# Transposes lagging their norm by three tiles and handed over between stages, and MLP squares made by VectorE from PSUM

## What was changed

In the norms of all streams that use `with_norm`, except the one of layer 1's MLP (i == 3), the transposes of a tile follow the norm of the third tile after it instead of the second. The transposes that end the MLP stream of a half of layer 0 are cut off (`hand_over`) and placed at the start of the next phase, each behind two units of that phase's MLP stream (`spread`, `work_beside`). The lead of phase 4's merge is 1.05 instead of 1.0. The up units of phases 3 and 4 that come before the phase's first index unit ("ix") are in SQUARE_V: VectorE makes their square as relu (SBUF) times the projection (PSUM), which equals the square of the relu, where GpSimd multiplied the relu by itself. Their PSUM bank comes free when VectorE is done, not when ScalarE is.

```diff
--- before.py
+++ after.py
@@ -127,13 +127,14 @@
 
 def with_norm(units, i, fed):
 
+    lag = 2 if i == 3 else 3
     out, wait = [], []
     for u in units:
         out.append(u)
         if u in fed:
             out.append(("n", i, fed[u]))
             wait.append(fed[u])
-            if len(wait) > 2:
+            if len(wait) > lag:
                 out.append(("nT", i, wait.pop(0)))
     return out + [("nT", i, t) for t in wait]
 
@@ -238,15 +239,41 @@
     return out + with_norm(last, 3, {("op", t, 1): t for t in tiles})
 
 
+def hand_over(units, n):
+
+    while units[-n - 1][0] == "nT":
+        n += 1
+    return units[:-n], units[-n:]
+
+
+def spread(late, work):
+
+    out = []
+    for u in late:
+        out += work[:2] + [u]
+        work = work[2:]
+    return out, work
+
+
+def work_beside(late, mlp, sparse, lead):
+    first, mlp = spread(late, mlp)
+    return first + merge(mlp, sparse, lead=lead)
+
+
+M00, T00 = hand_over(work_mlp(0, 0), 1)
+M01, T01 = hand_over(work_mlp(0, 1), 1)
 PHASES = [
     work_retention(),
     [("lro",)] + [("lm", 0, i) for i in range(4)] + work_ret_out(0),
-    merge(work_mlp(0, 0), work_ret_out(1) + work_tables() + [("wl", 0, c) for c in (3, 4, 2)]),
-    merge(work_mlp(0, 1), work_project(0) + work_attend(0) + [("wl", 1, c) for c in (3, 4, 2)], lead=1.1),
-    merge(work_mlp(1, 0), work_project(1) + work_attend(1)),
+    merge(M00, work_ret_out(1) + work_tables() + [("wl", 0, c) for c in (3, 4, 2)]),
+    work_beside(T00, M01, work_project(0) + work_attend(0) + [("wl", 1, c) for c in (3, 4, 2)], 1.1),
+    work_beside(T01, work_mlp(1, 0), work_project(1) + work_attend(1), 1.05),
     work_mlp(1, 1),
 ]
 ORDER = [u for phase in PHASES for u in phase]
+
+
+SQUARE_V = {u[1:] for phase in PHASES[3:5] for u in phase[:[v[0] for v in phase].index("ix")] if u[0] == "up"}
 
 
 RING_OF = {"v": "chunk", "g": "chunk", "s": "chunk", "st": "chunk", "o": "chunk", "qk": "qk", "oM": "out", "up": "mlp",
@@ -526,7 +553,12 @@
     wdnin = [mark("wdnin%d" % i, groups_m, 16) for i in range(2)]
     up_p = mark("up_p", [u[1:] for u in keys("up")])
     up_r = mark("up_r", [u[1:] for u in keys("up")])
-    up_q = mark("up_q", [u[1:] for u in keys("up")])
+    up_q = mark("up_q", [u[1:] for u in keys("up") if u[1:] not in SQUARE_V])
+    up_v = mark("up_v", [u[1:] for u in keys("up") if u[1:] in SQUARE_V])
+
+    def squared(u):
+        return (up_v if u in SQUARE_V else up_q).at(*u)
+
     dn_p = mark("dn_p", [u[1:] for u in keys("dn")])
     dn_a = mark("dn_a", [u[1:] for u in keys("dn")])
     xin = [mark("xin%d" % i, range(1, 4), 64) for i in range(2)]
@@ -756,6 +788,7 @@
                     pe.wait_ge(*tev.at(*BEFORE[f]))
                 else:
                     m = ix_c if kind == "ix" and HEADS[BEFORE[f][3]] == "AP" else emptied[kind]
+                    m = up_v if kind == "up" and BEFORE[f][1:] in SQUARE_V else m
                     pe.wait_ge(*m.at(*BEFORE[f][1:]))
             return pf[BANK[f]][:].bitcast(BF16) if RING_OF[f[0]] == "tp" else pf[BANK[f]]
 
@@ -876,7 +909,10 @@
                 if tl == 0:
                     pe.wait_ge(*wdnin[part].at(G))
                 if part == 0 and tl % 4 == 0:
-                    pe.wait_ge(*up_q.at(G, NJ - 1, tl // 4))
+                    for m in (up_q, up_v):
+                        made = [(G, j, tl // 4) for j in range(NJ) if (G, j, tl // 4) in m.value]
+                        if made:
+                            pe.wait_ge(*m.at(*made[-1]))
                 bank = fresh(u)
                 for j in range(NJ):
                     ins = pe.matmul(out=bank[:], lhsT=uT[:, j, tl * 128:(tl + 1) * 128], rhs=wdn[part][:, j, :],
@@ -1047,7 +1083,7 @@
                 n = ups[u[1:]]
                 act.wait_ge(*up_p.at(*u[1:]))
                 if n >= 2:
-                    act.wait_ge(*up_q.at(*up_list[n - 2]))
+                    act.wait_ge(*squared(up_list[n - 2]))
                 act.activation(out=rl[n % 2][:], in_=pf[BANK[u]][:], func=AF.Relu).then_inc(*up_r.up())
             elif kind == "dt" and u[2] == 7:
                 f = u[1]
@@ -1165,6 +1201,8 @@
                 act.activation(out=rden[:], in_=rden[:], func=AF.Exp, scale=-1.0).then_inc(*ev_r.up())
 
     def vector_program(dve):
+        ups = {u[1:]: i for i, u in enumerate(keys("up"))}
+
         def turns(names, a0, ki, kf, f, i):
 
             if i > 1:
@@ -1264,6 +1302,12 @@
                 dve.wait_ge(*om_p.at(t, half))
                 dve.wait_ge(*xain[t % 2].at(t))
                 dve.tensor_tensor(out=to, in0=to, in1=pf[BANK[u]][:], op=ALU.add).then_inc(*om_a.up())
+            elif kind == "up" and u[1:] in SQUARE_V:
+                _, G, j, tb = u
+                dve.wait_ge(*up_r.at(*u[1:]))
+                dve.wait_ge(*dn_p.at(G - 1, 1, tb * 4 + 3))
+                dve.tensor_tensor(out=uT[:, j, tb * 512:(tb + 1) * 512], in0=rl[ups[u[1:]] % 2][:],
+                                  in1=pf[BANK[u]][:], op=ALU.mult).then_inc(*up_v.up())
             elif kind == "dn":
                 _, G, part, tl = u
                 sl = slice(part * 512, (part + 1) * 512)
@@ -1499,7 +1543,7 @@
                     pool.dma_start(out=wdn[part - 2][:], in_=dram["mlp_w_down"][l][
                         g * FG:(g + 1) * FG, c0:c0 + 512].rearrange("(j p) n -> p j n", p=128)).then_inc(
                         *wdnin[part - 2].up())
-            elif kind == "up":
+            elif kind == "up" and u[1:] not in SQUARE_V:
                 _, G, j, tb = u
                 n = ups[u[1:]]
                 pool.wait_ge(*up_r.at(*u[1:]))
```

## The program it belongs to

```python
def rmsnorm(x, g):
    x32 = x.astype(jnp.float32)
    y = x32 * lax.rsqrt(jnp.mean(x32 * x32, axis=-1, keepdims=True) + EPS)
    return (y * g.astype(jnp.float32)).astype(x.dtype)

def sq_relu_mlp(h, w_up, w_down):          # 1024 -> 4096 -> 1024
    return jnp.square(jax.nn.relu(h @ w_up)) @ w_down

def reference(...):
    for i in range(DEPTH):                 # DEPTH = 2
        h = rmsnorm(x, attn_norm[i])
        if i % 2 == 0:
            x = x + retention(h, ...)
        else:
            x = x + sparse_attention(h, ...)   # q, k, v and indexer projected from h, then top-k attention
        h = rmsnorm(x, mlp_norm[i])
        x = x + sq_relu_mlp(h, mlp_w_up[i], mlp_w_down[i])
    return x
```

## Where the time went without the edit

| | |
|---|---|
| time, median of 3 runs | 2790.99 us (2789.95 to 2792.29) |
| profiled execution, own time | 2792.78 us |
| its span, slowest core (core 5) | 2791.2 us |
| spans of the 8 cores | 2777.4 to 2791.2 us |
| mean granted TensorE clock of that core | 0.892 |
| busy: TensorE matmul / VectorE / ScalarE / GpSimd | 2199.0 / 1108.4 / 1169.8 / 1069.9 us |

### Profiler output for the unedited kernel

How to read it: one execution, slowest core, us unless ns; L and a number is a source line. 1 busy time by engine, 2 the same in 40 slices (tenths; PEclk the granted TensorE clock), 3 DMA queues, 4 the chain that set the end, 5 groups by cost and what they waited for, 6 DMA issues and landing times.

```text
span 2791.2 us, 37612 instructions; the slowest of 8 cores (2777.4 to 2791.2 us)
## 1 busy us (share of the span) xinstructions
PE 2199.0 (79%) x10152; PEld 952.0 (34%) x10152; DVE 1108.4 (40%) x1998; ACT 1169.8 (42%) x2193; POOL 1069.9 (38%) x1448
## 2 busy tenths in 40 slices
PE   1479798893899995786788886765777878798999
PEld 0234343441444442332233343322232322344444
DVE  3525343440212252154467141347465647413122
ACT  2324343451322222333566533435584755753111
POOL 1334443441033232995323227971514233202432
PEclk9689899996999997897899998966888989899999
DMA  7150402009345457323123284121010101217553
GB/s 162 46 66 20 61 20 44 20 28 183 101 89 107 84 92 165 83 31 61 31 32 60 61 189 126 31 46 15 16 31 16 31 16 37 40 31 234 76 78 88
DMA packets 134569, 191.83 MB, mean 69 GB/s; under 512 B 10592, under 2 KB 109792, under 8 KB 134112
## 3 DMA queue, kind: packets, MB, share of 16 engines
q0 software_dynamic: 97744, 96.77, 24.2%
q1 hardware_dynamic: 36624, 92.66, 9.9%
HBM read 246.85 MB, written 39.32 MB: 103 GB/s over the span
## 4 chain that ended last, share of the span: by engine, by line
PE 52%; issue 12%; ACT 11%; POOL 10%; DVE 9%; DMA 4%; SPq 1%; DVEq 0%; ACTq 0%; POOLq 0%
PE pf L882 13%; PE pf L870 11%; PE pf L807 7%; PE pf L858 4%; PE pf L786 4%; ACT nmask L1134 3%; PE pf L914 2%; DMA rwo<-ret_w_out 2%; PE pf L939 1%; POOL rt L1544 1%; POOL rt L1541 1%; DVE score L1329 1%; PE pf L929 1%; POOL rt L1542 1%; POOL qkr L1548 1%
## 5 line engine op out<-in xcount | busy, mean ns | idle before, releaser
L882 PE MATMUL pf<-wdn,uT 128*128 128x512 bf16 x2048 | 520.2, 411 | 29.1 <-DVE xacc L1275 24.8
L870 PE MATMUL pf<-hT,wup 128*128 128x512 bf16 x2048 | 498.3, 397 | 7.6 <-ACT rl L1051 7.6
L1509 POOL TENSOR_TENSOR uT<-rl 128x512 bf16<-128x512 f32 x256 | 270.7, 1058 | 523.6 <-ACT rl L1051 523.2
L1275 DVE TENSOR_TENSOR xacc<-xacc,pf 128x512 f32<-128x512 f32 x256 | 175.6, 686 | 418.8 <-PE pf L882 418.4
L882 PEld LDWEIGHTS pf<-wdn,uT 128*128 128x128 bf16 x2048 | 208.4, 104 | 310.7 <-issue 114.4
L1051 ACT ACTIVATE rl<-pf 128x512 f32<-128x512 f32 x256 | 152.2, 595 | 345.3 <-PE pf L870 343.1
L870 PEld LDWEIGHTS pf<-hT,wup 128*128 128x128 bf16 x2048 | 205.3, 102 | 267.0 <-issue 53.7
L1156 ACT ACTIVATE ebuf<-pf 128x512 bf16<-128x512 f32 x272 | 158.0, 594 | 112.8 <-PE pf L931 107.8
L1134 ACT ACTIVATE nmask<-score,bst 128x512 bf16<-128x512 f32 (+6 forms) x112 | 152.4, 1360 | 35.3 <-DVE bst L1370 33.6
L1439 POOL TENSOR_SCALAR nst<-nst 128x1 f32<-128x1 f32 x64 | 14.7, 229 | 391.8 <-ACT hb L985 391.0
L1384 DVE TENSOR_SCALAR_CACHE_REDUCE nmask<-score,bst 128x384 bf16<-128x384 f32 (+6 forms) x112 | 157.8, 1409 | 7.1 <-DVE bst L1390 0.5
(11 more groups left out here) (169 smaller groups left out, 3358.9 us busy)
## 6 DMA issues: line engine op xcount, KB each, us to landing
wup<-mlp_w_up POOLq DMA_DIRECT2D x32, 1024.0 KB, 8.9
wdn<-mlp_w_down POOLq DMA_DIRECT2D x32, 1024.0 KB, 8.3
xacc<-xs SPq DMA_DIRECT2D x24, 512.0 KB, 9.7
xb<-x SPq DMA_DIRECT2D x16, 512.0 KB, 4.6
og<-ogs SPq DMA_DIRECT2D x64, 128.0 KB, 2.0
ogb<-og SPq DMA_DIRECT2D x16, 512.0 KB, 7.3
xs<-xacc SPq DMA_DIRECT2D x16, 512.0 KB, 3.9
win<-dsa_w_in POOLq DMA_DIRECT2D x8, 1024.0 KB, 11.7
```

The lines of the kernel that those rows point to most:

```text
L870: ins = pe.matmul(out=bank[:], lhsT=wup[j // 4][:, k, j % 4 * 128:(j % 4 + 1) * 128], rhs=hTh[2 * l][half][:, k, tb * 512:(tb + 1) * 512], ...
L882: ins = pe.matmul(out=bank[:], lhsT=uT[:, j, tl * 128:(tl + 1) * 128], rhs=wdn[part][:, j, :], start=(j == 0), stop=(j == NJ - 1))
L1275: dve.tensor_tensor(out=xacc[:, tl, sl], in0=xacc[:, tl, sl], in1=pf[BANK[u]][:], op=ALU.add).then_inc(*dn_a.up())
L1509: pool.tensor_tensor(out=uT[:, j, tb * 512:(tb + 1) * 512], in0=r[:], in1=r[:], op=ALU.mult).then_inc(*up_q.up())
```

## A guess before measuring

Bound differently by stage: TensorE waiting for norms and weights at the first half's MLP end, GpSimd beside each sparse projection. Gains of 45 us less 8 us given back make 2754 us, range 2730 to 2778 us.

## Measured

The kernel needs nearly the same time, 0.29% more.

The changed kernel took 2800.0 us (median of 11 runs) against 2791.28 us of the kernel before, timed beside it: the ratio is 1.0029, with a 95% interval of 1.0019 to 1.0038. It is slower by 0.3%, about 8 us, where 37 us less was forecast.

The account below looks back on a forecast made before the run.

Parts of the forecast that it names:

- four gains: Lag of three 12 us, up units between transposes 6, hand-over between sparse halves 5, squares off GpSimd 10 and 12.
- given back: Attention stages behind, chains of waits that the MLP only fills: 8 us of the gains lost there.
- 6 us at the projection weights: End of first half's MLP: eight up units between the last four transposes fill part of a 9.1 us DMA wait.
- 5 us between the halves: Hand-over between the two sparse halves, TensorE busy 19.6 of 38 us: only the last four transposes gain, 5 us.
- 12 us of the 19.3 us: End of first half's MLP: one more down matmul of time per norm wins back 12 us of TensorE's hb waits.
- forecast 22 us: Two sparse projections: squares leave GpSimd for idle VectorE, 15 and 17 us, of which 10 and 12 us pass through.
- the way to the other side: VectorE and ScalarE, in program order: a square waiting for its relu holds back normed heads; about 2800 us, slower 0.06.
- The rival with a time of 2800 us: Squares hold back normed heads, and attention short of MLP work starves TensorE and lowers its clock; chance of slower 0.06.

## Looking back

### Why the prediction was wrong

The forecast was 37 us less, from four gains and a small loss given back; measured were 8 us more. With the lag of three and the squares on VectorE alone the kernel took 0.9948 of the time before (0.9935 to 0.9961), a gain of about 15 us. With the hand-over of the last transposes added and nothing else it took 1.0038 (1.0022 to 1.0054), which costs 2791 x (1.0038 - 0.9948) = 25 us; with the hand-over and the lead of 1.05, the whole change, it took 1.0029, which costs 23 us. The hand-over is the main cause of the outcome, and the forecast had it down as a gain of 11 us. The price is not its own alone: with the lead added and no hand-over, the profiled execution took 2794.7 us, 19 us more than that of lag and squares alone. Either edit makes another list of units out of the same work, and both together cost no more than one.

**The hand-over.** In the kernel with lag and squares alone and in the changed one, medians of eight cores in us ("ix" are the index matmuls, with which the attention begins, "op" its output projection; half 0 and half 1 are the halves of the tokens in layer 1; phases are counted from 0):

| stage | lag and squares | hand-over and lead added | difference |
|---|---|---|---|
| start of phase 1 to the last op of half 0 | 970.6 | 975.5 | +4.9 |
| last op to first projection matmul, half 1 | 55.7 | 59.2 | +3.5 |
| projection, half 1 | 153.0 | 158.9 | +5.9 |
| first ix of half 1 to the end | 936.1 | 948.9 | +12.8 |

The step of the forecast that failed is that units placed in a wait win the time of the wait (6 us at the projection weights, 5 us between the halves). Filling is worth something only if the work moved away later shortens the stage it left. The stages behind are chains through GpSimd's rotated heads and then through VectorE, ScalarE and TensorE in the attention; the MLP only fills them.

In the first half a part of the price lies ahead of the transposes that were moved. Cutting them off changes the total cost that `merge` weighs in phase 2, so its units interleave otherwise. From phase 2's first up unit to the first of its last eight down projections it took 281.8 us with lag and squares alone and 287.6 with the change; over all kernels measured it took 286.6 to 289.0 us in the four with the hand-over and 281.0 to 282.8 in the four without. The last transposes themselves began 43.6 to 45.3 us after that down projection with the change, on all cores, where it was 39.4 us with lag and squares alone: they now share TensorE with up units, in a phase that has one PSUM bank for transposes and two for the MLP instead of two and four. No run separates these parts, and the forecast had neither.

In the second half the hand-over delays the start of the chain. GpSimd's first rt, the first product of a rotated head, came 17.3 us after the last down projection of the half before in the kernel before, 18.8 us with lag and squares alone, and 26.0 us with the change (medians of eight cores). Two things do this. The last transposes end 15.4 us after that down projection, since they share TensorE and ScalarE with up units; it was 10.4 us before and 12.4 with the lag of three alone, which leaves one more of them to the end. And four loads of xacc, 2 MB, now stand in SyncE's queue ahead of the tables that rt needs. SyncE's queue of the changed kernel in time (start, us, what is issued):

```profile
1664.29 2.11 SPq L744 DMA_DIRECT2D xacc<-xs  x4
1674.62 0.32 SPq L758 DMA_DIRECT2D tb_ca<-tab_ca  x1
1674.99 0.50 SPq L758 DMA_DIRECT2D tb_sa<-tab_sa  x1
1675.53 0.43 SPq L758 DMA_DIRECT2D tb_ci<-tab_ci  x1
1676.00 0.43 SPq L758 DMA_DIRECT2D tb_si<-tab_si  x1
```

The waits of GpSimd on core 5 around the second projection, in the kernel before (us in total, times, longest):

```profile
POOL uT L1509 <- ACT rl L1051: 8.7, 3, 7.6
...
POOL rt L1541 <- DMA tb_si<-tab_si: 1.2, 1, 1.2
POOL rt L1541 <- DVE raw L1317: 0.4, 1, 0.4
```

And in the changed kernel:

```profile
POOL rt L1585 <- DMA tb_si<-tab_si: 18.8, 1, 18.8
POOL rt L1585 <- DVE raw L1361: 11.5, 6, 3.4
```

GpSimd, which sets the pace here, sat idle for 18.8 us at one place until the tables had landed; before, it had squared one tile in that gap (the 7.6 us ahead of uT) and then waited 1.2 us, and with lag and squares alone it waited 13.7 us. With the requests for xacc and for the down weights put behind the tables, and TensorE's order as in the changed kernel, the rt came 21.2 us after the down projection. The transfers are therefore 4.8 of the 7.2 us that separate the changed kernel from the one with lag and squares alone; from the last op of half 0 to the first ix of half 1 they were worth about 3 us. The Trainium skill (DMA: Bandwidth & Descriptors, "Issuing engines are not separate DMA queues") says that transfers started by different engines run on the same 16 DMA engines and interleave. The trace agrees: in the first half, a projection weight of 1 MB asked for by GpSimd took 29.7 us to land with SyncE's loads of xacc and a further weight in flight, and 18.9 us with those requests behind it.

**The last attention stage.** The largest single loss, 12.8 us, lies after all code that the change touches by purpose. The work there is the same but for the down projections that stand ahead of the first ix: one in the list of the kernel before, three with the change, four with the lead back at 1.0, none with the lead but no hand-over, at 1.73 us each. What differs besides is the places of the MLP's units among the attention's. Where this phase's list is that of the kernel before, the stage took 940.3 us (before), 941.5 us (lag alone) and 936.1 us (lag and squares). With the change's list it took 948.9 us, 947.1 us with the squares back on GpSimd and 948.8 us with the requests moved. With two further lists it took 952.7 us (lead 1.0 with the hand-over) and 957.6 us (lead 1.05 without it). The kernel with the least work in it, at 952.7 us, is not the fastest. So the list sets most of it. On VectorE instead of GpSimd, the squares made it 5.4 us shorter with the first list and 1.8 us longer with the second; and with the second the stage began at 1839.0 to 1852.0 us and took the same to 1.8 us, so its start does not set it either. The forecast allowed 8 us "given back"; measured was a stage that did not shorten when seven down projections left it (99 instead of 106 units from the first ix to the first op, 662.8 instead of 662.6 us), and six of them then standing alone behind the last op, where the end of the phase grew from 9.1 to 19.9 us. The waits of TensorE from the first ix to the first op on core 5, with lag and squares alone (657.4 us):

```profile
PE pf L918 <- DVE xacc L1319: 19.2, 8, 4.4
PE pf L975 <- DVE qT L1460: 15.0, 5, 4.9
...
PE pf L958 <- DVE bst L1442: 13.1, 3, 6.1
...
PE pf L958 <- DVE nmask L1455: 2.2, 1, 2.2
```

And in the changed kernel (661.4 us):

```profile
PE pf L918 <- DVE xacc L1319: 22.8, 8, 6.3
PE pf L975 <- DVE qT L1460: 21.5, 6, 5.5
...
PE pf L958 <- DVE nmask L1455: 16.1, 4, 4.7
...
PE pf L958 <- DVE bst L1442: 10.3, 1, 10.3
```

The transposes of the mask of selected keys wait for VectorE 26.4 us where it was 15.3 (nmask and bst, which both come just ahead of them): VectorE reaches the mask of a query tile later against TensorE. Busy times of the stretch with lag and squares alone (columns TensorE matmul, weight load, VectorE, ScalarE, GpSimd, granted clock, DMA share, GB/s):

```profile
1830.70:2488.10 657.40, 508.95 (x1972) 189.16 (x1973) 349.41 (x565) 402.80 (x719) 195.79 (x206) 0.85 0.18 30
```

And in the changed kernel:

```profile
1835.60:2497.00 661.40, 499.24 (x1916) 182.87 (x1917) 344.12 (x557) 403.51 (x721) 193.25 (x204) 0.84 0.15 25
```

TensorE did 9.7 us less matmul work and the stretch took 4.0 us more. Which unit's shift costs this is not settled; no run moved a single one. The lead has no price of its own: with the hand-over, setting it back to 1.0 made the stage from the first ix to the end 3.8 us longer; without the hand-over, setting it to 1.05 made it 21.5 us longer. Both are only ways to another list.

**The lag of three.** Forecast were 12 us of the 19.3 us that TensorE's transposes waited for hb, the normed tile. With the lag alone the ratio was 1.0002 (0.9992 to 1.0012). The step that failed was to read the wait as the limit. The beat of these down projections is a loop that the transposes are no part of. In the changed kernel, core 5 (start, us, engine, operation):

```profile
1049.19 0.68 DVE L1319 TENSOR_TENSOR xacc<-xacc,pf 128x512 f32<-128x512 f32 x1
...
1049.97 1.06 ACT L1021 ACTIVATE hb<-xacc 128x1024 bf16<-128x1024 f32 x1 [3.27 <-DVE xacc L1319]
...
1051.28 0.22 POOL L1483 TENSOR_SCALAR nst<-nst 128x1 f32<-128x1 f32 x1 [2.55 <-ACT hb L1021]
1051.65 0.57 POOL L1486 TENSOR_TENSOR nst<-nst,mhalf 128x1 f32<-128x1 f32 x1
1052.40 1.28 DVE L1255 SCALAR_TENSOR_TENSOR hb<-xacc,nst,gain 128x1024 bf16<-128x1024 f32 x1 [2.53 <-POOL nst L1486]
1053.61 0.68 DVE L1319 TENSOR_TENSOR xacc<-xacc,pf 128x512 f32<-128x512 f32 x1
```

VectorE adds a tile (1049.19), ScalarE squares it, GpSimd makes the factor, VectorE scales the tile, and only then, in program order, adds the next one (1053.61): 4.42 us a tile, whatever the transposes do. The interval is the same with the lag of two: GpSimd's first step of the norm, in the kernel before,

```profile
1057.08 0.22 POOL L1439 TENSOR_SCALAR nst<-nst 128x1 f32<-128x1 f32 x1 [2.56 <-ACT hb L985]
...
1061.49 0.22 POOL L1439 TENSOR_SCALAR nst<-nst 128x1 f32<-128x1 f32 x1 [3.47 <-ACT hb L985]
```

is 4.41 us apart. So the last normed tile of the half began 37.9 us after the first of the last eight down projections with the lag alone, where it was 38.2, and its transposes 39.4 us after it, where it was 39.7. Of the 19.3 us, 8.1 (two waits, after 1080 us) were those of the last two tiles, behind the last down projection, where a longer lag puts no down projection between. A TensorE that no longer waits for hb waits for hT, ScalarE's copy of the transposes, which frees their PSUM bank: in the kernel with the lag alone, core 5, 1035 to 1240 us,

```profile
PE pf L808 <- ACT hT L1030: 14.9, 4, 4.8
...
PE pf L808 <- DVE hb L1255: 2.8, 2, 2.0
```

together 17.7 us, where it was 19.3. The lag did gain elsewhere: phase 1, the output projection of the first half, whose norms have it too, took 109.8 us instead of 115.2. In the time of the slowest core none of it is seen.

**Filling the wait for the projection weights.** Forecast were 6 us, from eight up units between the last four transposes. Only four stand there: the units taken two at a time from the MLP's stream are requests for transfers as often as projections. The wait was 9.1 us before and 11.3 us after on core 5, though four more up units stood ahead of it. From the first of the last eight down projections to the first projection matmul it took 52.5 us with lag and squares alone and 59.2 us with the change, which is about the 6.9 us of those four units: they filled nothing, because the transfers asked for beside them made the weights land later. With those requests put behind, it took 52.1 us, so there the units cost no time; but the projection then took 159.0 us where it was 151.4, and nothing was left. With the hand-over undone and all else kept, the first ix of half 0 came 6.5 us sooner after the start of phase 1, and the attention behind it took 3.8 us longer.

**The squares.** The mechanism was right and the size was two thirds: forecast 22 us, measured 0.9948 against 1.0002, so 15 us. In stages that is 7.9 us in the first projection, 4.7 us in the second, and 5.4 us from the first ix of half 1 to the end with the same list; for this last part no row gives the reason. The term was over-sized in the projections (12.6 us where 22 were forecast), since removing 15.6 us of squares from GpSimd in the second opened another wait: rt for raw, 0.4 us before, is 8.3 us with lag and squares alone, and 11.5 us with the change. VectorE takes its units in program order, and a square waits there until ScalarE's relu is done; a normed head behind it must wait too, though how often one was ready is not shown (changed kernel, waits of VectorE on core 5, 1690 to 1835 us):

```profile
DVE uT L1309 <- ACT rl L1087: 40.3, 10, 12.5
```

The forecast had named this as the way to the other side. The wait is there, but the squares are a gain all the same.

**The sum.** The squares' 15 us gained, nothing from the lag, less 23 us of hand-over and lead is 8 us lost, as measured. The rival with a time of 2800 us came true by number, and by luck: its squares that hold back the heads were a gain, and the attention stage was not starved of MLP work. TensorE's granted clock there was 0.84 on core 5, against 0.84 before and 0.85 with lag and squares alone; the units merely stood elsewhere.

### What to carry to other kernels

Work that only fills a chain of waits has little price where it stands, so moving it into an earlier gap wins nothing unless the chain starts sooner. Before moving it, look at what the chain's next stage needs first (here GpSimd's tables and the last transposes), and keep every request for a transfer and every unit behind that. When units of two streams are interleaved, expect any change of the order to move a chained stage either way (here 936 to 958 us for work that differed by four down projections, 7 us, at most, and the list with the least of it was not the fastest), and time it apart from the parts that take work away. Print the list that an edit makes: here half of the units forecast for a gap were requests, and a phase that nobody meant to touch was merged anew. A wait of TensorE is worth its length only if the loop that feeds it goes through the thing that is changed; here the loop ran through three other engines.

### What was not expected of the hardware

The program's last stage, from the first ix of half 1 to the end, took 936 to 958 us with four lists. Over the eight cores of one kernel it spread by 1.1 to 6.2 us: the order sets it far more sharply than the core does, while the stretch from phase 2's first up unit to the first projection matmul spread by 12 us over the cores of the changed kernel (342.5 to 354.7). Between the first ix and the first op of half 1, core 5, TensorE was busy 514.6 us with 106 up and down units in the kernel before, and 515.6 us with 103 of them with the lead set back to 1.0, at a mean granted clock of 0.84 and 0.83.
